# Cross-attention: 1/sum applied by the product that turns the probabilities, and values held stationary in the value product

### Which function is being tuned?

```python
def _memory_cross_attention(h, m, wq, wkv, gq, gk, wo):
    q = _rms_norm((h @ wq).reshape(B, S, XA_HEADS, HEAD_DIM), gq)
    k, v = jnp.split(m @ wkv, 2, axis=-1)
    k = _rms_norm(k.reshape(B, M, XA_HEADS, HEAD_DIM), gk)
    v = v.reshape(B, M, XA_HEADS, HEAD_DIM)
    s = jnp.einsum('bshd,bmhd->bhsm', q, k).astype(jnp.float32) * HEAD_DIM ** -0.5
    p = jax.nn.softmax(s, axis=-1).astype(v.dtype)
    o = jnp.einsum('bhsm,bmhd->bshd', p, v).reshape(B, S, D_XA)
    return o @ wo
```

### What was edited?

The reciprocal of the sums is taken for each token tile after its exponentials, and DVE makes four 128x128 matrices from it, the identity times 1/sum (`shares`, kept in `on` and `tmp`). PE turns the probabilities by an ordinary float32 product with these, where it had been a transpose. In the value product `memv` is stationary and `probT` moves, so that channels by tokens come out; two heads share the partitions of a bank. The multiplication by 1/sum and the turn of `on` are gone, and `oT_hi` and `oT_lo` are made from `G`. Two loads of the second layer's first expert weights now wait for the turns of `prob` where they had waited for the turn of the queries; the queue behind them is in order.

```diff
+        shares = [t.rearrange("p a b -> p (a b)").rearrange("p (h q) -> p h q", h=NH) for t in (on[:], tmp[:, 0])]
...
-                          7: (S("xqT"), TT * DEPTH), 8: (S("xqT"), TT * DEPTH), 9: (S("xqT"), TT * DEPTH), 10: (S("xqT"), TT * DEPTH),
+                          7: (S("xpT"), 4 * DEPTH), 8: (S("xpT"), 4 * DEPTH), 9: (S("xqT"), TT * DEPTH), 10: (S("xqT"), TT * DEPTH),
...
                 for tt in range(TT):
 
+                    pe.wait_ge(S("x_shares"), TT * l + tt + 1)
                     for j in range(NH):
-                        if j % 2 == 0:
-                            pe.wait_ge(S("xp"), 4 * TT * l + 4 * tt + j + 2)
                         for mt in range(TT):
-                            mm = pe.transpose(A[2 * tt + j // 2][:, (j % 2) * SEQ + mt * P:(j % 2) * SEQ + mt * P + P],
-                                              prob[:, tt, j, mt * P:mt * P + P], ident)
+                            mm = pe.matmul(A[2 * tt + j // 2][:, (j % 2) * SEQ + mt * P:(j % 2) * SEQ + mt * P + P],
+                                           prob[:, tt, j, mt * P:mt * P + P], shares[tt][:, j, :], start=True, stop=True)
                         if j % 2:
                             mm.then_inc(S("xpT"), 1)
                 pe.wait_ge(S("emptied"), 2 * unit_no(l, 16))
                 for tt in range(TT):
                     pe.wait_ge(S(f"xpT_out{tt}"), 2 * l + 2)
-                    for h in range(NH):
+                    for h in (0, 2, 1, 3):
+                        r = slice((h % 2) * HD, (h % 2) * HD + HD)
                         for mt in range(TT):
-                            mm = pe.matmul(G[tt][:, h * HD:h * HD + HD],
-                                           probT[:, tt, place(h), mt * P:mt * P + P], memv[:, mt, h * HD:h * HD + HD],
+                            mm = pe.matmul(G[tt][r, (h // 2) * P:(h // 2) * P + P], memv[:, mt, h * HD:h * HD + HD],
+                                           probT[:, tt, place(h), mt * P:mt * P + P],
                                            start=(mt == 0), stop=(mt == TT - 1))
                     mm.then_inc(S("xo"), 1)
-                for tt in range(TT):
-                    pe.wait_ge(S("xo_normed"), TT * l + tt + 1)
-                    for c in range(KB):
-                        mm = pe.transpose(A[tt][:, c * P:c * P + P], on[:, tt, c * P:c * P + P], ident)
-                    mm.then_inc(S("xoT"), 1)
...
                 for tt in range(TT):
-                    act_e.wait_ge(S("xoT"), TT * l + tt + 1)
-                    nc.scalar.activation(oT_hi[:, :, tt * P:tt * P + P], A[tt][:, 0:DB].rearrange("p (c t) -> p c t", c=KB),
+                    act_e.wait_ge(S("xo"), TT * l + tt + 1)
+                    nc.scalar.activation(oT_hi[:, :, tt * P:tt * P + P], G[tt][:, 0:DB].rearrange("p (c t) -> p c t", c=KB),
                                          ACT.Copy).then_inc(S("oT_hi"), 1)
...
+                for tt in range(TT):
+                    cols = slice(tt * NH, tt * NH + NH)
+                    dve.wait_ge(S("xp"), 8 * l + 4 * tt + 4)
+                    link(v.reciprocal(stat[:, 6, cols], stat[:, 4, cols]))
+                    for j in range(NH):
+                        h = tt * NH + (j % 2) * 2 + j // 2
+                        ins = v.tensor_scalar(shares[tt][:, j, :], ident, stat[:, 6, h:h + 1], None, ALU.mult)
+                    ins.then_inc(S("x_shares"), 1)
                 for hp in range(2):
                     dve.wait_ge(S("xpT"), 4 * l + hp + 1)
                     v.tensor_copy(probT[:, 0, 2 * hp:2 * hp + 2, :].rearrange("p h m -> p (h m)"),
                                   A[hp][:]).then_inc(S("xpT_out0"), 1)
-                dve.wait_ge(S("xp"), 8 * (l + 1))
-                link(v.reciprocal(stat[:, 6, :], stat[:, 4, :]))
                 split_to(base + XV0 + 3)
                 for tt in range(TT):
-                    dve.wait_ge(S("xo"), TT * l + tt + 1)
-                    v.tensor_tensor(on[:, tt, :].rearrange(heads, d=HD), G[tt][:, 0:DB].rearrange(heads, d=HD),
-                                    per_head(6)[:, tt * NH:tt * NH + NH], ALU.mult).then_inc(S("xo_normed"), 1)
-                for tt in range(TT):
                     dve.wait_ge(S("oT_hi"), TT * l + tt + 1)
-                    v.tensor_tensor(oT_lo[:, :, tt * P:tt * P + P], A[tt][:, 0:DB].rearrange("p (c t) -> p c t", c=KB),
+                    v.tensor_tensor(oT_lo[:, :, tt * P:tt * P + P], G[tt][:, 0:DB].rearrange("p (c t) -> p c t", c=KB),
                                     oT_hi[:, :, tt * P:tt * P + P].bitcast(F32), ALU.subtract).then_inc(S("oT_lo"), 1)
```

### Where does the old version spend its time?

How to read it: one execution, slowest core, us unless ns; L and a number is a source line. 1 busy time by engine, 2 the same in 40 slices (tenths; PEclk the granted TensorE clock), 3 DMA queues, 4 the chain that set the end, 5 groups by cost and what they waited for, 6 DMA issues and landing times.

```text
span 1511.4 us, 22574 instructions
## 1 busy us (share of the span) xinstructions
PE 1484.0 (98%) x7109; PEld 1213.0 (80%) x7109; DVE 1170.4 (77%) x1411; ACT 1007.7 (67%) x1270; POOL 81.6 (5%) x97
## 2 busy tenths in 40 slices
PE   7999999999999999999999999999999999999998
PEld 6778878788887778878888888888888888888887
DVE  5578776655545578776699889888898888888888
ACT  6574576544446574567677778777787777887775
POOL 2000210111100000210010000000000000000010
PEclk9999999999999999999899999999999999999999
DMA  9445552798865445564599999999999899998994
GB/s 319 158 152 178 167 183 83 250 352 310 304 190 168 143 148 175 162 209 178 184 345 407 410 327 380 397 336 409 362 361 407 327 410 364 359 409 319 410 406 168
DMA packets 168482, 427.92 MB, mean 283 GB/s; under 512 B 17425, under 2 KB 46305, under 8 KB 168257
## 3 DMA queue, kind: packets, MB, share of 16 engines
q1 hardware_dynamic: 159744, 397.18, 72.0%
q0 software_dynamic: 8640, 29.63, 5.1%
HBM read 402.62 MB, written 24.12 MB: 282 GB/s over the span
## 4 chain that ended last, share of the span: by engine, by line
PE 93%; ACT 4%; DVE 2%; issue 1%; DMA 0%; SPq 0%; DVEq 0%; ACTq 0%
PE G L587 15%; PE G L588 14%; PE G L589 14%; PE A L589 13%; PE A L587 13%; PE A L588 13%; PE T L1079 1%; PE A L624 1%; PE T L587 1%; PE T L588 1%; ACT hT_hi L1253 1%; PE T L589 1%; PE T L643 1%; PE T L637 1%; PE G L925 0%
## 5 line engine op out<-in xcount | busy, mean ns | idle before, releaser
L1606 DVE TENSOR_TENSOR w_lo<-raw,w_hi 128x1024 fp32r<-128x1024 f32 x218 | 268.8, 1250 | 110.7 <-ACT w_hi L1191 110.3
L1191 ACT ACTIVATE w_hi<-raw 128x1024 fp32r<-128x1024 f32 x218 | 226.7, 1058 | 186.4 <-PE G L589 133.4
L1618 DVE TENSOR_TENSOR w_lo<-raw,w_hi 128x1024 fp32r<-128x1024 f32 (+1 forms) x240 | 265.8, 1157 | 17.9 <-ACT w_hi L1209 17.9
L1209 ACT ACTIVATE w_hi<-raw 128x1024 fp32r<-128x1024 f32 (+1 forms) x240 | 232.8, 1009 | 37.4 <-PE A L589 34.4
L587 PE MATMUL G<-w_hi,hT_hi 128*128 128x512 f32 (+1 forms) x616 | 244.4, 397 | 6.2 <-DVE w_lo L1606 4.0
L588 PE MATMUL G<-w_hi,hT_lo 128*128 128x512 f32 (+1 forms) x616 | 240.3, 390 | 0.0
L589 PE MATMUL G<-w_lo,hT_hi 128*128 128x512 f32 (+1 forms) x616 | 240.2, 390 | 0.0
L1618 DVE TENSOR_TENSOR w_lo<-spare_m,w_hi 128x1024 fp32r<-128x1024 f32 (+1 forms) x160 | 181.8, 1152 | 0.9
L1209 ACT ACTIVATE w_hi<-spare_m 128x1024 fp32r<-128x1024 f32 (+1 forms) x160 | 156.7, 1004 | 11.3 <-PE A L589 10.8
L587 PE MATMUL A<-w_hi,eT_hi 128*128 128x512 f32 (+1 forms) x396 | 150.8, 381 | 0.0
L589 PE MATMUL A<-w_lo,eT_hi 128*128 128x512 f32 (+1 forms) x396 | 149.1, 376 | 0.0
(11 more groups left out here) (413 smaller groups left out, 2348.4 us busy)
## 6 DMA issues: line engine op xcount, KB each, us to landing
raw<-in_moe_w_gu SPq DMA_DIRECT2D x114, 512.0 KB, 7.8
spare_m<-in_moe_w_gu SPq DMA_DIRECT2D x71, 512.0 KB, 8.0
raw<-in_moe_w_down SPq DMA_DIRECT2D x70, 512.0 KB, 8.1
raw<-in_w_gate SPq DMA_DIRECT2D x128, 256.0 KB, 3.1
spare_m<-in_moe_w_down SPq DMA_DIRECT2D x49, 512.0 KB, 8.2
raw<-in_ffn_w_gu SPq DMA_DIRECT2D x88, 256.0 KB, 4.1
raw<-in_moe_w_gu SPq DMA_DIRECT2D x56, 384.0 KB, 5.6
raw<-in_w_in SPq DMA_DIRECT2D x80, 256.0 KB, 4.5
```

What stands on the lines that cost most here:

```text
L1191: nc.scalar.activation(w_hi[slot(k)][:], buffer[:], ACT.Copy).then_inc(hi_ready, 1)
L1209: nc.scalar.activation(e_whi[j][:, 0:width], e_raw[e_raw_slot(m)][:, 0:width], ACT.Copy).then_inc(hi_ready, 1)
L1606: v.tensor_tensor(w_lo[slot(k)][:], buffer[:], w_hi[slot(k)][:].bitcast(F32), ALU.subtract).then_inc(lo_ready, 1)
L1618: v.tensor_tensor(e_wlo[j][:, cols], e_raw[e_raw_slot(m)][:, cols], e_whi[j][:, cols].bitcast(F32), ALU.subtract).then_inc(lo_ready, 1)
```

### What were the times without the change?

| what | value |
|---|---|
| time, median of 3 runs | 1513.14 us (1510.91 to 1513.63) |
| span of the profiled execution | 1511.4 us |
| PE busy | 1484.0 us (98%) |
| DVE busy | 1170.4 us (77%) |
| ACT busy | 1007.7 us (67%) |
| chain that ended last, by engine | PE 93%, ACT 4%, DVE 2%, issue 1% |
| value products in layer 0 and layer 1 begin at | 256.58 us and 708.25 us |
| output products in layer 0 and layer 1 begin at | 261.35 us and 713.02 us |

### What was expected?

The prediction took a serial chain from exponentials to output product, with ACT setting the pace after the turns, to bound the kernel. Its 1.65 us twice made 3.3 us, giving 1516.3 us, 8 times in 10 within 1513.2 to 1519.0.

### What happened to the run time?

The edit hardly moved the run time (+0.2%).

The kernel after takes 1516.79 us (median of 16 runs, 1516.06 to 1519.26) and the kernel before, measured beside it, 1513.89 us (16 runs, 1510.91 to 1515.87). The ratio is 1.002 with a 95% interval of [1.0013, 1.0027]: slower by 2.9 us between the medians, and by 2.0 to 4.1 us by the interval.

A forecast was written before the change was run, and what follows sets the result against it.

The forecast's parts named there:

- within 0.2%: Whole kernel: the case that its time would stay within 0.2% of before, given a chance of 0.42.
- slower by over 0.2%: Whole kernel: the case that it would lose more than 0.2% in time, given a chance of 0.51.
- 1.65 us a layer: From exponentials to output product: the delay forecast for each layer, counted twice for 3.3 us.
- A serial chain in each layer, twice over: From exponentials to output product nothing streams; a serial chain sets the end, once in each of two layers, 1.65 us each.
- The diagonals stand before the turns, 1.1 us a tile: On DVE, a reciprocal and four 0.24 us tensor-scalars, about 1.1 us, between tile 1's last exponential and first turn.
- A turn of two records in place of one: On PE, each turn becomes a two-record product; tile 1's eight turns take 1.75 us, the last ending near 258.7.
- ACT carries the delay and takes off 0.69 us: ACT's last copy ends about 2.2 us later; less its idle 0.69 us, `oT_hi` of tile 0 starts 1.5 us later.
- The value product stays about as long: On PE, 16 float32 products of two records each; streaming 128 columns should hold a record at 0.11 us as before.
- Nothing behind absorbs the delay: Behind the output product DVE is busy without a gap, 2.35 us a weight-piece pair, so the next products are delayed too.
- The later expert loads cost nothing: Loads of expert weights issued later have time to catch up and cost nothing.

### Why was the prediction right, and the step that failed?

The kernel became slower by 2.9 us between the medians (2.0 to 4.1 by the interval) because the probabilities of the second token tile are turned later, and ACT's fixed order hands that delay to the output product. The stretch from tile 1's first exponential to the output product went from 7.42 to 9.13 us in each of the two layers, 3.42 us in all. Two kernels show the cause. With the turns left as two-record products but not waiting for the diagonals, the stretch was 7.45 us and the time 1513.86 us, 1.0002 of before. With the whole change kept and one weight piece and the table load moved ahead of ACT's copies, it was 7.70 us and 1514.03 us, again 1.0002. The prediction was 3.3 us slower than a median of 1513.14 us, given as 1516.3 us; measured was 1516.79 us against 1513.89 us. The range from 1513.2 to 1519.0 us reached down to no loss at all, and the measured ratio of 1.002 stands on the edge between the prediction's "within 0.2%" (0.42) and "slower by over 0.2%" (0.51). So what bears the forecast out is the path and the length of the stretch more than the time. That the 1.65 us a layer came so close to 1.71 us is partly luck: the turns were put 0.3 us too short, and the sum took a value between the 1.5 us forecast for tile 0's `oT_hi` and the 1.7 us for tile 1's, while the output product starts behind tile 0's alone, which moved by 1.73 us.

The experiments split the stretch. With the second half of the change alone (values stationary, no scaling, no turn of `on`) it was 6.61 us, 0.81 us less than before. With the diagonals made and awaited as well, but the turns still transposes of one record, it was 8.21 us, 1.60 us more. With the second record of each turn, the whole change, it was 9.13 us, 0.92 us more. The wait is thus the larger of the two costs.

- **A serial chain in each layer, twice over.** Right. The stretch grew by 1.71 us in both layers, against a forecast of 1.65 us.
- **The diagonals stand before the turns, 1.1 us a tile.** Right in size: the reciprocal (0.18 us) and four tensor-scalars (0.87 us) took from 257.31 to 258.40 us. But it is not tile 1's diagonals alone that held the turns, as the prediction had it. Tile 0's start only when DVE is done with the maxima of tile 1, so PE, free at 255.25 us, waits until 256.36 us (1.11 us of idle time); tile 0's turns then end at 258.41 us, and tile 1's diagonals at 258.40 us. Either would have held PE.
- **A turn of two records in place of one.** Right in kind, and put 0.3 us too short: 2.05 us for a tile's eight turns, first start to last end, against 1.75 us predicted for tile 1's, which left out the last product's own 0.28 us. The last turn ended 2.5 us later, counted from tile 1's first exponential (5.17 against 2.65 us), where 2.1 us was predicted. With transposes put back the stretch was 0.9 us shorter in the trace, but the ratio of the timed runs (1.0017 [1.0008, 1.0026]) doesn't separate that kernel from the changed one; only runs of the same granted clock, 0.997, do (1514.68 to 1514.81 us against 1516.40 to 1517.43 us).
- **ACT carries the delay and takes off 0.69 us.** Right in mechanism. The weight piece behind ACT's copies started 2.5 us later, where 2.2 was predicted, and `oT_hi` 1.7 us later, where 1.5 was predicted; the idle time of 0.69 us was used up. For tile 1's `oT_hi` 1.7 us was predicted, and it was 1.71 us (9.37 against 7.66 us behind the first exponential).
- **The value product stays about as long.** Wrong; this step failed. It went from 3.68 us (256.41 to 260.09) to 2.57 us for as many records, 32. The prediction took the streaming of 128 columns to hold a record for 0.11 us as before; it was 0.074 us. It cost the forecast nothing, because PE had idle time there: in the changed kernel the output product waits 1.47 us behind the value product for `oT_lo`. Once ACT's order was mended, the value product was on the path, and only there does its shorter length count.
- **Nothing behind absorbs the delay.** Right. In layer 0 the first feed-forward product moved from 271.13 to 274.25 us, 3.12 us, while the output product moved 3.13 us; 1.42 us of both was there before the change acts. Layer 1 doesn't test this as well, since the clock fell in its router in both kernels, for different lengths.
- **The later expert loads cost nothing.** Right. With the whole change kept, the two awaited loads issued just as late as in it (5.19 us behind tile 1's first exponential; before the change, 2.66 us ahead of it) and only ACT's order mended, the kernel took 1514.03 us, 1.0002 of before.

The second half of the change was good by itself: with it alone, without the diagonals, the kernel took 1511.77 us, 0.9987 [0.9979, 0.9996] of before. The diagonals and the turns by them took back that and more, 2.52 us a layer.

### What carries over to other kernels?

An operation that is dropped behind a wait is worth only that wait: here a scaling and a turn were worth 0.8 us a layer, nearly all of it ACT's 0.69 us of idle time, while the operations that replaced them stood ahead of the same queue and added 2.5 us. Before folding a factor into an earlier operand, ask when the factor is known: 1/sum is known only behind the last exponential, and here its use moved from behind the value product to ahead of the turns. When an engine works in order, look for table loads and unrelated work queued behind the operation that has become late: moving 2.33 us of it into a new 2.00 us idle gap gave back 1.43 us a layer.

### What did the runs show of the hardware?

- **A plain float32 product's pace goes with its stationary columns here.** With 128 stationary and 64 moving columns a record took 0.11 us; with 64 stationary and 128 moving columns (3.68 and 2.57 us for 32 records, less 0.27 us for the last) 0.074 us, though twice as many columns stream. The lists of the instructions that read `memv`, before and after (ns min/median/max):

```profile
L925 PEld LDWEIGHTS G<-memv,probT x64: 190/192/192, 256.3 to 711.4; 128*128 128x128 f32 x64
```

```profile
L927 PEld LDWEIGHTS G<-probT,memv x64: 132/137/137, 260.4 to 717.6; 128*64 128x64 f32 x64
L927 PE MATMUL G<-probT,memv x64: 272/273/323, 260.4 to 717.7; 128*64 128x128 f32 x64
```

  The weight load fell from 192 to 137 ns and the pace with it. Where the turns were plain products against the identity, with 128 stationary and 128 moving columns, 32 records took 3.73 us, again 0.11 us a record. So with 128 stationary columns 64 or 128 moving ones made no difference, and with 128 moving columns 64 stationary ones were faster. This is for plain float32 products: the weight loads of the transposes before, of 128 columns too, took 141 ns. The Trainium skill, "TensorE: Matmul & The Clock Gate", section "Step-by-step: what each phase is for", says that the time of a weight load grows with its column count; the trace agrees for the plain products.
- **A table load cost 1.4 us in ACT's order.** In the changed kernel it ran from 262.11 for 1.28 us, with 0.03 us ahead of it, and `oT_hi` started at 263.51 us. The Trainium skill's page "ScalarE: Activation LUTs", section "What ACT_TABLE_LOAD costs", gives about 1.28 us for the load and about 1.38 us of draining besides; the first agrees, and the second doesn't appear in this trace, so the measurement decides.
- **The same idle time of PE did not always cost clock.** Behind 3.1 us of standing still in layer 0, four of the six profiled executions (one of each kernel) show the longer level (445.65 to 445.81 us between the stretches) and two the shorter one (444.25 us). With differences of 2 to 3 us to be told apart, the stretch in the trace decided where the timed runs could not.
